# MoE: the router on the unnormalized residual, and expert 0's rows picked on the chip by one-hot matmuls

**Profiler page.** The page is one execution under the profiler, slowest core; times in us unless marked ns, Lnnn a source line. Parts: engine busy times, 40 slices in busy tenths (PEclk is TensorE's granted clock), DMA queues, the critical chain, the costliest instruction groups (busy, mean ns, idle before and its releaser), DMA issues.

```text
span 1759.0 us, 39006 instructions
## 1 busy us (share of the span) xinstructions
PE 1622.6 (92%) x17210; PEld 1141.1 (65%) x17210; DVE 387.4 (22%) x844; ACT 282.6 (16%) x591; POOL 138.0 (8%) x198
## 2 busy tenths in 40 slices
PE   7989999999999999998987699879998999999982
PEld 5789998777777778666656244369534469844431
DVE  2999112111100201665523100000000000001002
ACT  2410001200000222555421110100010100001011
POOL 0273000200000001122200100000000000000001
PEclk9999999999999998999998799999999999999997
DMA  9665566495484552669866699998999999899995
GB/s 262 178 195 185 193 203 215 149 395 168 142 324 157 145 137 88 257 218 298 289 145 226 230 377 392 391 378 310 352 368 402 382 400 368 337 347 385 386 389 188
DMA packets 275137, 481.54 MB, mean 274 GB/s; under 512 B 33072, under 2 KB 149690, under 8 KB 274584
## 3 DMA queue, kind: packets, MB, share of 16 engines
q1 hardware_dynamic: 245216, 396.72, 65.2%
q0 software_dynamic: 13120, 45.15, 7.4%
q10 hardware_dynamic: 16632, 37.15, 5.6%
HBM read 446.33 MB, written 40.98 MB: 277 GB/s over the span
## 4 chain that ended last, share of the span: by engine, by line
PE 50%; issue 44%; ACT 2%; DVE 2%; DMA 1%; POOL 0%; ACTq 0%; POOLq 0%; DVEq 0%
PE ps L1599 17%; PE ps L1658 9%; PE ps L1772 5%; PE ps L1786 2%; PE ps L1964 2%; PE ps L1822 2%; PE ps L1883 1%; PE ps L1975 1%; PE ps L2031 1%; PE ps L1568 1%; PE ps L1879 1%; ACT arena L983 1%; PE ps L1914 1%; PE ps L1896 1%; ACT arena L992 1%
## 5 line engine op out<-in xcount | busy, mean ns | idle before, releaser
L2176 PE MATMUL ps<-arena 128*32 128x512 f32 (+2 forms) x3456 | 297.0, 498 | 18.0 <-DMA arena<-in_moe_w_up 16.9
L1599 PE MATMUL ps<-arena 128*128 128x288 f32 x1216 | 301.6, 410 | 0.7 <-DVE arena L1416 0.7
L1599 PEld LDWEIGHTS ps<-arena 128*128 128x128 f32 x1216 | 232.4, 192 | 66.5 <-DVE arena L1416 0.9
L2176 PEld LDWEIGHTS ps<-arena 128*32 128x32 f32 x3456 | 113.0, 111 | 186.7 <-issue 149.3
L2124 PE MATMUL ps<-arena 128*128 128x128 f32 x1408 | 159.3, 276 | 8.0 <-DMA arena<-in_moe_w_gate 8.0
L2124 PEld LDWEIGHTS ps<-arena 128*128 128x128 f32 x1408 | 159.0, 193 | 8.9 <-issue 8.9
L1658 PE MATMUL ps<-arena 64*64 64x128 f32 x4096 | 158.7, 310 | 5.3 <-issue 5.3
L2215 PE MATMUL ps<-arena 128*32 128x256 f32 x2640 | 149.1, 380 | 12.9 <-DMA arena<-in_moe_w_down 12.9
L1658 PEld LDWEIGHTS ps<-arena 64*64 64x64 f32 x4096 | 154.3, 249 | 9.4 <-issue 8.8
L2215 PEld LDWEIGHTS ps<-arena 128*32 128x32 f32 x2640 | 82.7, 109 | 75.0 <-DMA arena<-in_moe_w_down 19.4
L1514 DVE TENSOR_TENSOR arena<-arena,ps 64x512 f32<-64x512 f32 (+2 forms) x36 | 23.7, 659 | 483.8 <-ACT arena L1057 242.3
(11 more groups left out here) (360 smaller groups left out, 1267.7 us busy)
## 6 DMA issues: line engine op xcount, KB each, us to landing
arena<-in_moe_w_gate SPq DMA_DIRECT2D x88, 1024.0 KB, 11.8
arena<-in_moe_w_up SPq DMA_DIRECT2D x88, 1024.0 KB, 10.8
arena<-in_moe_w_down SPq DMA_DIRECT2D x88, 1024.0 KB, 11.5
arena<-in_cache_kv SPq DMA_DIRECT2D x176, 256.0 KB, 5.4
arena<-in_cache_kv POOLq DMA_DIRECT2D x80, 256.0 KB, 7.2
xg_scratch<-arena POOLq DMA_DIRECT2D x26, 512.0 KB, 21.3
arena<-in_conv_w_pw SPq DMA_DIRECT2D x12, 1024.0 KB, 12.0
arena<-in_ffn_w_gate SPq DMA_DIRECT2D x11, 1024.0 KB, 11.8
```

Source lines behind the costliest of these rows:

```text
L1599: ins = mm(dst, w[:, k, c * P:(c + 1) * P], rhs[:, k, :], start=(k == 0), stop=(k == KD - 1))
L2176: ins = mm(ps[quarter(j), bank, c0:c0 + width], x, w[m][:, k, cols], start=(kk == 0), stop=(kk == KD - 1), skip_group_check=True)
```

**Old kernel.**

- time, median of 3 runs: 1757.99 us (1753.77 to 1760.86)
- the profiled execution: its own time, its span: 1760.94 us, 1759.0 us
- granted TensorE clock, mean of the span: 0.972
- TensorE matmul busy: 1622.6 us (92%), 17210 matmuls
- TensorE weight load busy: 1141.1 us (65%)
- VectorE, ScalarE, GpSimd busy: 387.4 us (22%), 282.6 us (16%), 138.0 us (8%)
- DMA, mean over the span: 274 GB/s, 481.54 MB

**Reference program.**

```python
def rmsnorm(x, g):
    y = x32 * lax.rsqrt(jnp.mean(x32 * x32, axis=-1, keepdims=True) + EPS)
    return (y * g.astype(jnp.float32)).astype(x.dtype)

def moe_ffn(x, w_router, wg, wu, wd):
    logits = (xf @ w_router).astype(jnp.float32)
    top_v, top_i = lax.top_k(logits, TOP_K_EXPERTS)        # 2 of 8
    top_w = jax.nn.softmax(top_v, axis=-1)
    combine = jnp.sum(jax.nn.one_hot(top_i, N_EXPERTS, dtype=jnp.float32) * top_w[..., None], axis=1)
    for e in range(N_EXPERTS):                             # D_FF_EXPERT = 2816
        out = out + combine[:, e:e + 1].astype(x.dtype) * swiglu(xf, wg[e], wu[e], wd[e])
...
        h = h + out                                        # out: attention, projected by nsa_w_out
        xn = rmsnorm(h, p['norm_ffn'][i])
...
            h = h + moe_ffn(xn, p['moe_w_router'][e], ...)
    return rmsnorm(h, p['norm_final']), ...
```

**Modification.** The router's weights are multiplied once by the gain of the norm, the router's matmuls read `hT` itself, and the scale of each token (`rcol`) is applied to the exponents only. Half of the router and half of the turning of `hT` stand before the last unit of the output projection. ScalarE takes the sum of squares from the turned rows. Expert 0's rows are picked by a matmul of the turned residual with a one-hot matrix `chosen` (the position among expert 0's tokens, times the token's scale), turned, and multiplied by the gain. The scattered rows `Xn` are made by VectorE from the turned residual, behind that, and the load of expert 1's rows stands in the middle of expert 0.

```diff
@@ TensorE
+            def route(k0, k1):
+                for k in range(k0, k1):
+                    if k % 2 == 0:
+                        pe.wait_ge(sem("norm_out"), NO + k // 2 + 1)
+                    for t, (t0, n) in enumerate(TILES):
+                        ins = mm(ps[0:n, 0, 8 * t:8 * t + 8], hT[:, k, t0:t0 + n], wr[:, k, :], start=(k == 0 and t == 0),
+                                 stop=(k == KD - 1), skip_group_check=True)
+                return ins
+            def rows_turned(half):
+                for t, (t0, n) in enumerate(TILES):
+                    for c in range(4):
+                        ins = tr(ps[0:n, (1, 4)[half] + t, c * P:(c + 1) * P], hT[:, 4 * half + c, t0:t0 + n], ident)
+                    ins.then_inc(sem("hn_mm"), 1)
             for j in range(4):
+                if j == 3:
+                    route(0, 4)
+                    rows_turned(0)
                 w = slot(START["wout"] + j).rearrange("p (k n) -> p k n", k=KD)
...
-            pe.wait_ge(sem("wout_done"), 1)
-            norm(3, sqM)
...
+            route(4, KD).then_inc(sem("rt_mm"), 1)
             rows_turned(1)
+            mm(ps[:, 7, 0:P], ones, before, start=True, stop=True)
             pe.wait_ge(sem("mk_ready"), 1)
...
-            rows_turned(2)
-            pe.wait_ge(sem("xr_ev"), 3)
...
+            pe.wait_ge(sem("hn_ev"), 6)
+            pe.wait_ge(sem("norm_out"), NO + 5)
+            for half in range(2):
+                for t, (t0, n) in enumerate(TILES):
+                    ins = mm(ps[0:C0, 4 + half, :], chosen[0:n, t, :], hN[0:n, t, 512 * half:512 * half + 512],
+                             start=(t == 0), stop=(t == 2))
                 ins.then_inc(sem("hn_mm"), 1)
+            for c in range(KD):
+                if c % 4 == 0:
+                    pe.wait_ge(sem("hn_ev"), 7 + c // 4)
+                ins = tr(ps[:, 6 + c // 4, (c % 4) * P:(c % 4) * P + C0], Ye[0:C0, c * P:(c + 1) * P], ident[0:C0, 0:C0])
+            ins.then_inc(sem("xt_mm"), 1)
...
-            pe.wait_ge(sem("hn_ev"), 3)
-            rows_in(1)
@@ ScalarE
-            act.wait_ge(sem("wout_done"), 1)
-            norm(3)
...
+            sc.activation(small[:, 7:8], ident[:, 0:1], ACT.Sqrt)
+            for half in range(2):
+                for t, (t0, n) in enumerate(TILES):
+                    act.wait_ge(sem("hn_mm"), 3 * half + t + 1)
+                    rows, cols = ps[0:n, (1, 4)[half] + t, :], slice(512 * half, 512 * half + 512)
+                    sc.activation(hN[0:n, t, cols], rows, ACT.Copy).then_inc(sem("hn_ev"), 1)
+                    sc.activation(Xn[0:n, t, cols], rows, ACT.Square, accum_out=halfsq[0:n, t, half:half + 1])\
+                      .then_inc(sem("hn_sq"), 1)
+            act.wait_ge(sem("norm_sq"), KD + 5)
+            sc.activation(rcol, ssq, ACT.Sqrt, scale=1.0 / D, bias=eps).then_inc(sem("norm_root"), 1)
             act.wait_ge(sem("rt_max"), 1)
...
+            sc.activation(small[:, 7:8], ident[:, 0:1], ACT.Silu)
+            for half in range(2):
+                act.wait_ge(sem("hn_mm"), 7 + half)
+                sc.activation(Ye[0:C0, 512 * half:512 * half + 512], ps[0:C0, 4 + half, :], ACT.Copy).then_inc(sem("hn_ev"), 1)
...
-            act.wait_ge(sem("xg_out"), 6 * 16)
-            next_rows(0)
-            rows_in(1)
-            next_rows(1)
...
+                    if n == 0 and q == 2:
+                        act.wait_ge(sem("xg_out"), 6 * 16)
+                        next_rows(1)
@@ VectorE
+            v.tensor_tensor(wr, wr, vec[:, FFN1:FFN1 + KD].unsqueeze(2).to_broadcast([P, KD, NE]), ALU.mult)
...
-            norm(3, sqM)
...
+            link(v.scalar_tensor_tensor(out=at0, in0=pfx[:, :, 0], scalar=1.0, in1=mk8[:, :, 0], op0=ALU.add, op1=ALU.mult))
+            link(v.tensor_scalar(at0, at0, -1.0, None, ALU.add))
+            dve.wait_ge(sem("hn_sq"), 6)
+            v.tensor_tensor(ssq, halfsq[:, :, 0], halfsq[:, :, 1], ALU.add).then_inc(sem("norm_sq"), 1)
+            dve.wait_ge(sem("norm_root"), 4)
+            link(v.reciprocal(rcol, rcol))
+            for t, n in tiles:
+                ins = v.tensor_scalar(chosen[0:n, t, :], ps[0:n, 7, 0:C0], at0[0:n, t:t + 1], rcol[0:n, t:t + 1],
+                                      ALU.is_equal, ALU.mult)
+            ins.then_inc(sem("norm_out"), 1)
...
+            dve.wait_ge(sem("xt_mm"), 1)
+            turned = ps[:, 6:8, :].rearrange("p a (b c) -> p (a b) c", c=P)
+            v.tensor_tensor(XeT[:, :, 0:C0], turned[:, :, 0:C0],
+                            vec[:, FFN1:FFN1 + KD].unsqueeze(2).to_broadcast([P, KD, C0]), ALU.mult).then_inc(sem("xe_ev"), 1)
+            dve.wait_ge(sem("gam_in"), 32)
+            for t, n in tiles:
+                v.scalar_tensor_tensor(out=Xn[0:n, t, :], in0=hN[0:n, t, :], scalar=rcol[0:n, t:t + 1], in1=gainF[0:n, :],
+                                       op0=ALU.mult, op1=ALU.mult).then_inc(sem("xr_ev"), 1)
```

More of the change, by code:

```diff
@@ L342, in build @@
         ssq = take(3)
+        halfsq = take(3, 2)
+        rcol = take(3)
+        at0 = take(3)
         rkA = take(3, NE, NE)
@@ L345, in build @@
         HT = He.rearrange("p a b -> p (a b)")
+        C0 = CAPS[0]
+        chosen = HT[:, 0:3 * C0].rearrange("p (t c) -> p t c", t=3)
+        gainF = XeN
+        NO = 3 * KD
         key8 = take(NE)
+        cnt8 = take(NE)
         rank8 = take(NE)
@@ L709, in _ @@
                     kv_unit(gp, page, pr, u)
-            gp.wait_ge(sem("wout_done"), 1)
-            gain = a["norm_final"]
-            gp.dma_start(gam, bass.AP(tensor=gain.tensor, offset=gain.offset, ap=[[0, P], [1, D]])).then_inc(sem("gam_in"), 16)
+            gp.wait_ge(sem("o_mm"), PAIRS)
+            for dst, gain in ((gainF, a["norm_ffn"][1]), (gam, a["norm_final"])):
+                gp.dma_start(dst, bass.AP(tensor=gain.tensor, offset=gain.offset, ap=[[0, P], [1, D]])).then_inc(sem("gam_in"), 16)
             gp.wait_ge(sem("xg_zero"), 26 * 16)
@@ L996, in _ @@
                   .then_inc(sem("pt_out"), 1)
-            act.wait_ge(sem("wout_done"), 1)
-            norm(3)
[L1000 to L1004, removed]
+            sc.activation(small[:, 7:8], ident[:, 0:1], ACT.Sqrt)
[8 more added lines that the diff above has]
+            sc.activation(rcol, ssq, ACT.Sqrt, scale=1.0 / D, bias=eps).then_inc(sem("norm_root"), 1)
             act.wait_ge(sem("rt_max"), 1)
             for t, (t0, n) in enumerate(TILES):
-                ins = sc.activation(pe8[0:n, t, :], lg[0:n, t, :], ACT.Exp, bias=m8[0:n, t, 0:1])
+                ins = sc.activation(pe8[0:n, t, :], lg[0:n, t, :], ACT.Exp, bias=m8[0:n, t, 0:1], scale=rcol[0:n, t:t + 1])
             ins.then_inc(sem("rt_exp"), 1)
[L1010 to L1014, removed]
+            sc.activation(small[:, 7:8], ident[:, 0:1], ACT.Silu)
+            for half in range(2):
+                act.wait_ge(sem("hn_mm"), 7 + half)
+                sc.activation(Ye[0:C0, 512 * half:512 * half + 512], ps[0:C0, 4 + half, :], ACT.Copy).then_inc(sem("hn_ev"), 1)
             def rows_in(n):
@@ L1084, in _ @@
                 act.wait_ge(sem("y_put"), YPUT[NE] + 2 * NE * 48)
-                act.wait_ge(sem("xe_in"), (3 * NE + 2) * 16)
+                act.wait_ge(sem("xe_in"), (3 * NE + 1) * 16)
             act.wait_ge(sem("y_put"), YPUT[NE])
-            act.wait_ge(sem("xe_in"), (NE + 2) * 16)
+            act.wait_ge(sem("xe_in"), (NE + 1) * 16)
             act.sem_inc(sem("y_all"), 1)
@@ L1420, in _ @@
                 dve.wait_ge(slot_used, START["wout"] + j + 1)
[L1421 to L1424, removed]
-            norm(3, sqM)
+                if j == 1:
+                    v.memset(halfsq, 0.0)
+                v.tensor_tensor(hT[:, 2 * j:2 * j + 2, :], hT[:, 2 * j:2 * j + 2, :], ps[:, 2 * j:2 * j + 2, 0:T],
+                                ALU.add).then_inc(sem("norm_out"), 1)
+            v.memset(Hs[0:64], 0.0)
             link(v.memset(lg, 0.0))
@@ L1429, in _ @@
             tiles = [(t, n) for t, (_, n) in enumerate(TILES)]
-            v.tensor_copy(lg[:, 0:2, :], ps[:, 4, 0:16].rearrange("p (t e) -> p t e", t=2))
-            link(v.tensor_copy(lg[0:TSN, 2, :], ps[0:TSN, 4, 16:24]))
-            v.tensor_reduce(m8[:, :, 0:1], lg, AXX, ALU.max, negate=True).then_inc(sem("rt_max"), 1)
+            v.tensor_copy(lg[:, 0:2, :], ps[:, 0, 0:16].rearrange("p (t e) -> p t e", t=2))
+            link(v.tensor_copy(lg[0:TSN, 2, :], ps[0:TSN, 0, 16:24]))
+            v.tensor_reduce(m8[:, :, 0:1], lg, AXX, ALU.max, negate=True)
             si, sj = lg.unsqueeze(3).to_broadcast([P, 3, NE, NE]), lg.unsqueeze(2).to_broadcast([P, 3, NE, NE])
@@ L1446, in _ @@
             dve.wait_ge(sem("pfx_mm"), 1)
-            v.tensor_copy(pfx[:, 0:2, :], ps[:, 5, 0:16].rearrange("p (t e) -> p t e", t=2))
-            link(v.tensor_copy(pfx[0:TSN, 2, :], ps[0:TSN, 5, 16:24]))
-            count = ps[:, 5, 24:32]
```

(26 more changed lines are left out.)

**Effect.** New time over old: 0.9907, so faster.

The changed kernel took 1741.86 us (median of 8 runs, 1737.21 to 1749.18) against 1759.57 us of the kernel before (median of 8, 1753.77 to 1761.88): a ratio of 0.9907, 95% interval 0.989 to 0.9924, so 13 to 19 us and 17.7 by the medians. In the runs beside the experiments it was 1740.94 against 1758.60 us (0.9905, 0.9888 to 0.9922).

The account below looks back on a forecast made before the run. The prediction took TensorE to be bound by a chain of small steps before expert 0. Its terms gave 27 us in place of 46.1, a start 19 us earlier; it forecast 1738 us, range 1729 to 1747.

Parts of the forecast that it names:

- its own sum: From the projection's end to expert 0: 27 us in place of 46.1, so expert 0 starts 19 us earlier.
- The path: Output projection's last addition to expert 0's first matmul: small steps bound TensorE for 46.1 us; an earlier start carries through nearly whole.
- Expert 0's first weights: At expert 0's start: issued during the projection, so they should be there; no size given.
- the wait for expert 0's rows: Before expert 0: 13.19 us of the 46.1 us, as rows go to DRAM by indirect stores and come back.
- half the router and 12 transposes ahead of the projection's last unit: Before the projection's last quarter: delays it by at most 6.9 us, taken as 4.
- from the projection's last addition to the logits (the router's second half): After the projection: half of the router's 7.97 us, 4.0 us.
- from the logits to the prefix counts: After the router: the chain takes 5.0 us, as in the kernel before (956.78 to 961.74).
- positions, root, one-hot building: After the prefix counts: 2.0 us, with the reciprocal, estimated from the small VectorE steps.
- the six one-hot matmuls: Before expert 0: six 512-column matmuls, two records each at 592 ns, 7.1 us.
- evictions, transposes and handoffs behind them: Before expert 0: two evictions, a guess, 1.5 us; eight transposes, 1.9 us; handoffs, 1.5 us.
- all, in place of 46.1: Projection's end to expert 0: 23.0 us of steps plus 4 of delay, 27 us against 46.1 us before.
- The other side: Middle of expert 0: expert 1's scatter beside the weight stream might hold ScalarE some 25 us, ending at about 1764 us.

**Why the prediction was right.**

The prediction said 1738 us, from 1729 to 1747, and faster with a chance of 0.90; 1741.86 us lies within. By its own sum (1757.99 less 19) it would have been 1739. Two executions of the changed kernel were profiled: the first took 1737.21 us, the second 1740.90 us.

**The path.** It held that between the end of the attention's output projection and expert 0 a chain of small steps is the limit, and that expert 0's start carries to the end. That is the main cause of the outcome, and it was shown: the stretch from the projection's first matmul to expert 0's first went from 79.0 to 57.8 us in the first trace and to 61.6 us in the second; the lead was still there at the last expert's store 750 us later (23.9 us in the first trace against that of the kernel before); and with the change in place but expert 0 held for 19.1 us the kernel took 1757.94 us, against 1758.60 us of the kernel before and 1740.94 us of the changed kernel beside it. Expert 0's first weights were there, as it had assumed: its first matmul was released by VectorE's last step (1.05 us of idle time in both traces) and not by a transfer.

**Two shares.** The prediction named the wait for expert 0's rows (13.2 us) and the norm ahead of the router, without pricing them apart. With the trip through DRAM alone put back the kernel took 1752.12 us; with the router's wait for the norm put back, and with it the place of the whole router behind the projection, 1751.86 us; against 1740.94 us of the changed kernel on that chip these are 11.2 and 10.9 us. They make 22.1 us and not the 17.7 of the whole change, in part since the trip through DRAM that was put back is longer than the old one: from the prefix counts to expert 0 it took 24.8 us, where the kernel before took 22.2. The medians of those two kernels, with runs that spread over 16 us, are not sharp enough to divide the rest; that spread goes with the mean granted clock (with the router's wait put back, 1743.41 us at 0.977 and 1759.75 us at 0.964).

**The terms.** The prediction's sum for the new stretch beside the two traces, in us:

| step | forecast | first trace | second trace |
|---|---|---|---|
| half the router and 12 transposes ahead of the projection's last unit | 4 | 4.14 | 5.81 |
| from the projection's last addition to the logits (the router's second half) | 4.0 | 2.67 | 2.67 |
| from the logits to the prefix counts | 5.0 | 6.11 | 5.14 |
| positions, root, one-hot building | 2.0 | 2.49 | 2.49 |
| the six one-hot matmuls | 7.1 | 7.23 | 10.35 |
| evictions, transposes and handoffs behind them | 4.9 | 2.29 | 2.28 |
| all, in place of 46.1 | 27.0 | 24.93 | 28.74 |

The router's half took less because TensorE's clock was granted in full there (1.00 over 941 to 944 us in the first trace), where the forecast's rate came from the kernel before, in which it was 0.50 (949 to 957 us). The evictions and what belongs to them took less since the first 512 columns of the rows are copied while the other 512 are multiplied. The term that was mis-sized the other way is the six one-hot matmuls: they were priced at one rate, from the mean of another group, and in the second trace, at a granted clock of 0.54, they took 3.3 us more than that. That the sum came within 2 us of the second trace is in part luck: these errors stand against each other.

**From the start to the time.** By the first trace expert 0 starts 21 to 22 us earlier, yet the time fell by 17.7 us by the medians. The other 4 us are not lost behind the start: from there to the last store it took 747.7 us before, 745.8 and 745.4 us in the two traces of the changed kernel. They come of the pair of executions: the first is the fastest of its eight, 4.7 us under their median, while the profiled execution of the kernel before was 1.4 us over the median of that kernel. The second trace stands near the median, and there the stretch is 17.4 us shorter than before. The two traces differ by 3.8 us in that stretch and by 3.7 us in the time, and the difference goes with TensorE's granted clock, above all in the one-hot matmuls. The prediction did not count that clock. The slowest run (1749.18 us) had the lowest mean granted clock of the eight, 0.968, and the fastest the highest, 0.976; where in the slowest run it fell is open, since no trace of it was taken.

**The other side.** The prediction feared that ScalarE would be held some 25 us in the middle of expert 0 by the scatter of the rows for expert 1. That did not come: the last of its six stores was issued at 970.5 us and the load of expert 1's rows at 996.6, in its turn, and ScalarE's idle time behind that place was 4.98 us, where at the same place one unit earlier and one unit later it was 5.00 and 4.99. TensorE had no wait on those rows.

With the trip through DRAM put back, 4.5 us passed from the issue of the last indirect store to the issue of the load that needs it (3.0 us in the kernel before), and 3.3 us more until TensorE had the rows, of 0.5 MB. The Trainium skill, "DMA: Bandwidth & Descriptors", section "Anatomy of one DMA — SWDGE (gpsimd) path", states that a DMA issued by GpSimd has a fixed cost of some 2.0 us, most of it the receipt of the write, whatever its size. The store goes by that path, and its 4.5 and 3.0 us are longer than that; how much of them is fixed no run here shows.

**What to carry to other kernels.**

Ahead of a long stage that is fed by prefetched weights, the start of the stage is the currency: sum the chain of small steps up to it. Here a microsecond saved there was a microsecond at the end, to within 3 us in six traces; the first weights had landed by then in all of them. A norm that only scales each row need not stand ahead of a linear step: its gain goes into the weights and its scale to where the result is used. Read a long wait as the name of the last arrival, not as the gain to be had: here the wait was 13.2 us in the kernel before and 21.9 us in a faster kernel.

**What the runs showed of the hardware.**

The same kernel was granted TensorE's clock differently in two executions, at the same place. Ahead of the projection's last unit 12 transposes took 1.53 us in one and 2.82 us in the other; the granted clock was 1.00 over 929 to 933 us in the first, 0.74 on the mean over 930 to 935 in the second, where TensorE was busy for the whole 5 us with the router's 8-column matmuls and the transposes. So the clock fell there, between its two levels of 2.4 and 1.2 GHz, without an idle gap. In two more kernels with the same work at that place (the trip through DRAM put back; expert 0 held) the transposes took 1.53 us as well. What made it fall in the one execution no run here shows.

The one-hot matmuls, started after a gap of 2.6 us in both executions, took 7.23 us at a granted clock of 0.80 and 10.35 us at 0.54. The difference in the whole stretch was 3.8 us, and 3.7 us in the time.

A wait of TensorE went with a lower clock behind it too. The first stretch of expert 0, up to its first 128x128 matmul, took 17.3 us in the three traces in which no long wait stood ahead of it, and 18.6, 17.7 and 18.4 us in the three with a wait of 13.2, 21.9 and 20.2 us. The granted clock over about its first 6 us was 0.72 to 0.73 in the former, and 0.50, 0.66 and 0.51 in the latter.

The Trainium skill, "TensorE: Matmul & The Clock Gate", section "Part 4: PE-mode transpose", states that the full clock does not engage for transposes. The first execution does not agree: its 12 transposes ran at 128 ns each at a granted clock of 1.00.
